# The squares of x for the first norm move from ScalarE to GpSimd

**Trace summary.** One profiled execution on the slowest core, in us unless ns is written; L12 is line 12 of the kernel. 1 busy time (PEld: TensorE's weight loads), 2 busy tenths in 40 slices (PEclk: granted clock), 3 DMA queues, 4 the chain that ended last, 5 costly groups with the idle time before them and its releaser, 6 DMA issues.

```text
span 240.4 us, 5417 instructions; the slowest of 8 cores (230.7 to 240.4 us)
## 1 busy us (share of the span) xinstructions
PE 229.7 (96%) x2421; PEld 129.3 (54%) x2421; DVE 86.9 (36%) x116; ACT 73.1 (30%) x149; POOL 21.5 (9%) x26
## 2 busy tenths in 40 slices
PE   7699999999899959999999999999999999999993
PEld 6699986776687327445344343444434445534431
DVE  0579678989980046280103123100110101100003
ACT  2777598320042004851020123411110102220011
POOL 1000000058700730000000000000000000000000
PEclk9799999999999967999999999999999999999999
DMA  6999998999999999999996999999999999998001
GB/s 135 288 319 326 346 337 278 304 324 238 313 311 347 344 332 320 337 350 320 323 312 208 352 319 327 342 326 327 342 350 335 348 342 339 345 328 331 1 3 65
DMA packets 14654, 71.15 MB, mean 296 GB/s; under 512 B 3684, under 2 KB 4708, under 8 KB 7336
## 3 DMA queue, kind: packets, MB, share of 16 engines
q1 hardware_dynamic: 13208, 66.54, 83.7%
q0 software_dynamic: 1280, 4.20, 5.3%
q10 hardware_dynamic: 144, 0.08, 0.2%
HBM read 69.87 MB, written 0.93 MB: 294 GB/s over the span
## 4 chain that ended last, share of the span: by engine, by line
PE 94%; DMA 3%; issue 1%; ACT 1%; DVE 0%
PE ps L589 38%; PE ps L612 19%; PE ps L553 10%; PE ps L694 9%; PE ps L667 5%; PE ps L564 4%; DMA xw<-x_w 3%; PE ps L784 2%; PE ps L807 2%; PE ps L795 1%; PE ps L682 1%; PE ps L619 1%; PE ps L830 1%; PE ps L840 0%; PE ps L834 0%
## 5 line engine op out<-in xcount | busy, mean ns | idle before, releaser
L589 PE MATMUL ps<-w_raw,hfT 128*32 128x512 f32 (+1 forms) x384 | 42.0, 559 | 0.0
L1258 DVE SCALAR_TENSOR_TENSOR hid<-ps,small,silu_f 64x256 f32<-64x256 f32 (+2 forms) x12 | 6.7, 589 | 48.7 <-PE ps L612 29.5
L612 PE MATMUL ps<-w_raw,hfT 128*32 128x256 f32 (+1 forms) x384 | 22.5, 361 | 0.0
L589 PE MATMUL ps<-w_raw,aT 128*32 128x512 f32 x176 | 20.6, 593 | 0.0
L589 PEld LDWEIGHTS ps<-w_raw,hfT 128*32 128x32 f32 x384 | 11.7, 110 | 15.9 <-issue 12.1
L589 PE MATMUL ps<-w_raw,hq 128*32 128x512 f32 (+1 forms) x192 | 20.1, 530 | 0.0
L612 PEld LDWEIGHTS ps<-w_raw,hfT 128*32 128x32 f32 x384 | 12.2, 110 | 14.5 <-issue 10.2
L1048 ACT ACTIVATE silu_f<-ps,small 64x256 f32<-64x256 f32 (+2 forms) x12 | 6.6, 548 | 31.4 <-PE ps L589 27.8
L1068 DVE TENSOR_TENSOR w_lo<-w_raw,w_hi 128x2048 fp32r<-128x2048 f32 x6 | 13.6, 2278 | 2.3 <-ACT w_hi L858 2.3
L612 PE MATMUL ps<-w_raw,hq 128*32 128x256 f32 (+1 forms) x192 | 12.3, 344 | 1.5 <-issue 1.5
L553 PE MATMUL ps<-hH,w_hi 128*128 128x258 f32 x64 | 11.0, 298 | 2.7 <-ACT w_hi L906 2.7
(11 more groups left out here) (166 smaller groups left out, 318.0 us busy)
## 6 DMA issues: line engine op xcount, KB each, us to landing
w_raw<-w_units SPq DMA_DIRECT2D x57, 1024.0 KB, 16.3
xw<-x_w SPq DMA_DIRECT2D x8, 516.0 KB, 10.5
g_o<-g_post SPq DMA_DIRECT2D x1, 384.0 KB, 9.3
xo<-x_own SPq DMA_DIRECT2D x1, 384.0 KB, 9.9
g_y<-g_post SPq DMA_DIRECT2D x1, 384.0 KB, 13.3
u_out<-uT SPq DMA_DIRECT2D x1, 256.0 KB
y_out<-yy SPq DMA_DIRECT2D x1, 256.0 KB
consts<-consts SPq DMA_DIRECT2D x1, 218.0 KB, 13.6
```

The source lines that it names most:

```text
L589: last = pe.matmul(ps[TILE * j:TILE * j + TILE, b, 0:n], rows_[:, k, TILE * (j % 2):TILE * (j % 2) + TILE], w, start=(first and i == 0), s ...
L612: last = pe.matmul(out, rows_[:, k, TQ:ROW], w, start=(first and i == 0 and b != b_p), stop=(done and i == len(ks) - 1), skip_group_check= ...
L1258: dve.scalar_tensor_tensor(out=hid[TQ:P, i % 2, cols], in0=bank[TQ:P, 0:cols.stop - cols.start], scalar=r_2[TQ:P, n:n + 1], in1=silu_f[TQ: ...
```

**Timings so far.**

- time, median of 3 runs: 242.17 us (241.9 to 242.5)
- the profiled execution's own time: 242.52 us
- its span, slowest core (core 3): 240.4 us (230.7 to 240.4 over the cores)
- PE busy: 229.7 us, 96% of the span
- DVE busy: 86.9 us, 36%
- ACT busy: 73.1 us, 30%
- POOL busy: 21.5 us, 9%
- DMA: 71.15 MB, mean 296 GB/s
- chain that ended last: PE 94%, DMA 3%, issue 1%, ACT 1%, DVE 0%

**Task.**

```python
def rms_norm(x, g):
    xf = x.astype(jnp.float32)
    y = xf * lax.rsqrt(jnp.mean(xf * xf, axis=-1, keepdims=True) + EPS)
    return (y * g.astype(jnp.float32)).astype(x.dtype)

def layer(x, ...):
    h = rms_norm(x, g_pre_mix)
    proj = h @ w_in
    ...
```

**Change tried.** The loop over the eight slices on ScalarE no longer squares x. GpSimd, after its opening memsets and ahead of its wait for `idx_ready`, runs a loop of its own that multiplies each slice with itself. The buffers, the semaphores and their counts stay as they were: a square still waits for its slice of x and, from the third on, for an add of VectorE.

```diff
@@ -904,9 +904,6 @@
                         act.wait_ge(s.ld_x[k], 16)
                         act.activation(hH[:, k], xT[:, k], ACT.Identity, scale=g_mix(k)).then_inc(s.norm_h, 1)
                         act.copy(w_hi[:, k // KU, k % KU], xw[:, k, T:T + C]).then_inc(s.hi_done, 1)
-                        if k >= 2:
-                            act.wait_ge(s.sq_added, max(1, k - 2))
-                        act.activation(sq[:, k % 2], xT[:, k], ACT.Square).then_inc(s.sq_ready, 1)
                     act.wait_ge(s.ld_const, 16)
                 elif what == "KR":
                     act.wait_ge(s.zeroed, 2)
@@ -1267,6 +1264,12 @@
                                 (cT[:, :, OWN:ROW], 0.0), (tT[:, :, OWN:ROW], 0.0)):
                 pool.memset(tile, value).then_inc(s.zeroed, 1)
 
+            for k in range(KD):
+                pool.wait_ge(s.ld_x[k], 16)
+                if k >= 2:
+                    pool.wait_ge(s.sq_added, max(1, k - 2))
+                pool.tensor_tensor(sq[:, k % 2], xT[:, k], xT[:, k], ALU.mult).then_inc(s.sq_ready, 1)
+
             def load_page(out, cache, j):
 
                 return pool.indirect_dma_start(out=out, out_offset=None, in_=cache,
```

**After the run.** The edit cost 1.8% of the run time.

The changed kernel takes 247.27 us against 242.33 us for the kernel before, each the median of six runs taken together. The ratio is 1.0181, with a 95% interval of 1.0133 to 1.0228: slower by 1.8%. The profiled execution took 246.32 us, with a span of 244.5 us on its slowest core, now core 1; before, it was core 3 with 240.4 us. Core 1 itself went from 237.9 to 244.5 us, core 3 from 240.4 to 243.8.

A forecast was written before the change was run, and what follows sets the result against it. The prediction took TensorE to bound the kernel, waiting in the opening stage for VectorE's sum of squares. A sum about 6 us late gave 242.2 + 6 = 248 us, range 243.5 to 252; slower 0.86.

The forecast's parts named there:

- TensorE sets the end, and the sum of squares has half a microsecond of slack: Opening stage: TensorE is 94% of the chain; VectorE delivers the sum at 25.03 us, sum matmuls start at 25.59.
- Taking the squares off ScalarE removes nothing from the path: Opening stage: eight squares of about 0.64 us leave ScalarE, which TensorE does not wait for there.
- its rival: Opening stage: squares run undisturbed beside VectorE, ScalarE's 1.5 us wait vanishes, 242.1 us; faster 0.04, within 0.3% 0.10.
- The two engines hold each other up: Opening stage: GpSimd's squares and VectorE's passes with two SBUF inputs take turns, read from indirect DMAs of 0.95 and 2.96 us.
- Each of eight slices costs 1.1 us more, 3.0 instead of 1.88, and the sum starts 6 us late: Opening stage: 1.88 + 1.1 = 3.0 us a slice puts the last add near 31.5 instead of 25.03.
- The estimate of the square: GpSimd, opening stage: a two-input pass over 128x516 takes twice a 0.53 us memset, 1.1 us.
- Nearly all of it reaches the end: Behind the opening stage: loads behind the reciprocal shift, later stages keep their pace, so nearly all 6 us reach the end.

**Why the prediction was right, and where its sum was off.**

**The cause.** The kernel went from 242.33 to 247.27 us because GpSimd's squares and VectorE's passes beside them hold each other up, so that the sum of squares, for which TensorE waits, comes late; behind that wait TensorE also ran at its lower clock for a while on some cores, about 1 of the 4.6 us by which the opening stage grew. A square takes 1.04 us alone and 1.43 as a rule beside VectorE; a VectorE pass that meets one in full takes 1.53 us instead of 0.68. Five to seven passes a core took over 1.1 us. With ScalarE's squares kept, and GpSimd's made as well for nobody to use, the kernel still slowed, from 242.78 us on that chip to 245.89 us (ratio 1.0105, interval 1.0072 to 1.0138) and the last add came 3.9 us late; with memsets of the same 1.04 us in place of the squares it took 242.71 us (ratio 0.9989, interval 0.9939 to 1.0040) and no pass grew. So it is neither the dependency on GpSimd nor its being busy. What the memset lacks is the reading of SBUF and the multiplication; no run here separates the two. That VectorE's two inputs are the other half was not tried with squares either, as all its passes of that stage have two. The nearest rows are of the kernel before, core 3: an indirect DMA of GpSimd that started beside VectorE's two-input multiply took 2.96 us, and one that ran wholly beside a one-input reduction 0.95.

```profile
53.33 2.22 DVE L1155 TENSOR_REDUCE yc<-prod 128x64 f32<-128x1984 f32 x1
54.53 0.95 POOL L1272 DMA_INDIRECT keys<-cache_k,idx  x1 [0.27 <-issue]
```

The Trainium skill, page "SBUF — State Buffer", section "SBUF: two separate sides", says that GpSimd and VectorE share a pair of ports as an exclusive lock, taken by a VectorE operation with two SBUF inputs only against a GpSimd one that reads SBUF; whichever starts first keeps it to its end. By that rule, the trace agrees on both counts: 0.68 to 1.53 us beside a square, 0.68 beside a memset. The Trainium skill, page "GPSIMD Engine Reference", section "2.1 Instruction dispatch", puts a two-input body at about 2.5 cycles an element; with the 1.2 GHz of its section "1. Specifications" that makes an estimate of 1.08 us for 516 elements, against 1.04 measured.

**Step by step.**

- *TensorE sets the end, and the sum of squares has half a microsecond of slack.* Right for the slowest core, which had 0.56 us between the last add and the sum matmuls. Five of the eight cores had none to spare: their sum followed the add by 0.15 us, as on every core in the changed kernel. The mean was 0.52 us before and 0.15 after, and TensorE's wait for that add was 2.5 us on seven cores of eight.
- *Taking the squares off ScalarE removes nothing from the path.* Right for TensorE, but not the whole story. ScalarE's wait of 1.5 us for an add, ahead of the third square, had also held VectorE back by 1.3 us on every core, and in the changed kernel at most 0.5 us is left of that. The forecast saw this in its rival only; VectorE's idle time between its passes fell by 1.2 us as a mean over the cores.
- *The two engines hold each other up.* Right for the squares. The rows that it was read from show one direction only: indirect DMAs on GpSimd took 2.96 us where they started beside a two-input multiply and 0.95 as a rule, while the multiply took 2.23 us beside one that it held up. That VectorE's passes would grow as well, those rows do not show; the 1.53 us beside a square do.
- *Each of eight slices costs 1.1 us more, 3.0 instead of 1.88, and the sum starts 6 us late.* This term was too large. A slice took 2.72 us. The estimate of the square (twice the time of a memset, 1.1 against 1.04) came out well. But a pass that a square holds up ends only 0.54 us after the square (18.99 against 18.45), not 0.68, so a square costs VectorE 0.85 us, and one or two of the first squares fell into VectorE's idle time while x was still arriving. (Eight slices of 3.0 us from 6.8 us end at 30.8; the forecast's 31.5 counts from VectorE's first pass, at 7.54.) In numbers, as means over the cores: VectorE's passes grew by 5.2 us together, about 6.25 times 0.85; less the 1.2 us of idle time given back that is 4.0, and the last add came 4.0 us later (22.25 against 18.25 us after the first rounding of x). With the 0.4 us of slack used up, the sum started 3.6 us late, not 6.
- *Nearly all of it reaches the end.* Right: the rest of the kernel behind the keys took 201.9 us before and 201.7 after, as means over the cores.
- *Missing: TensorE's clock.* Behind its 2.5 us of idling, TensorE fell to the lower clock level on five of eight cores (granted clock 0.58 over 4 us on the slowest), and the stretch from the sum to the end of the keys took 9.5 to 9.8 us instead of 8.15; that is 1.0 us as a mean over the cores. In a second profiled execution of the same kernel it was three cores and 0.6 us. With ten matmuls of zeros in the wait, all eight cores took 8.1 to 8.2 us in each of two profiled executions, and the time was 244.99 us (ratio 1.0087, interval 1.0056 to 1.0119, against 1.0181 for the change alone on another chip). On a common chip the medians were 245.36 and 246.66 us, with intervals that overlap, so the size of this part at the end of the kernel is known from the records only.

3.6 and 1.0 make the 4.6 us by which the opening stage grew, against 4.9 between the medians. The forecast of 248 us was close partly by luck: a term that was 2.4 us too large stood where a term of 1 us was missing. The direction was right, and so was the conflict of the two engines as its cause.

**What stays open.** Why some cores kept the full clock, no run here tells. In the two profiled executions of the changed kernel it fell on eight of sixteen cores; five of the other eight had waited the same 2.5 us and three 1.7 to 2.0. Where both engines squared, TensorE idled 2.35 us on core 2 in the middle of the stage and its clock fell; on core 7 it idled 2.38 us and kept it.

**What to carry to other kernels.**

Before work moves from ScalarE to GpSimd, look at what VectorE does at that time. Here its operations had two SBUF inputs and ran back to back, and a GpSimd square of 1.04 us cost 0.85 us on VectorE's own timeline, however idle GpSimd looked. GpSimd's memsets cost it nothing. And price a wait of TensorE twice: 2.5 us of idling drew up to 1.6 us more at the low clock on some cores, and with a place for every square, where TensorE waited at most 1.3 us for VectorE, no core lost its clock at the sum.

**What was not expected of the hardware.**

- A VectorE pass that met a square in full went to 1.5 to 1.6 us whichever it was, `hL`, `xw_lo` or an add; one that met only a part of a square went to between 0.9 and 1.5 us.
- Giving GpSimd a place for each square, so that it never waits, changed the last add by only 0.7 us, and yet the kernel took 244.90 us (ratio 1.0088), as little as with the matmuls of zeros, with the full clock on all cores behind the sum. The number of long passes was the same, but they fell earlier, and TensorE waited 1.0 to 1.3 us for the last add instead of 2.5; whether that is why the clock stayed up was not tried by itself.
